# Earlier head splits and shared statistics copies in the second attention half

### Which function is being tuned?

```python
# three groups, (window, dilation) = (128,1), (512,4), (2048,16); 16 heads of 64
for g, (window, dilation) in enumerate(DILATED_GROUPS):
    q = apply_rope(qkv[:, :, g, 0], cos, sin)
    k = apply_rope(qkv[:, :, g, 1], cos, sin)
    o, lse = dilated_window_attention(q, k, qkv[:, :, g, 2], dilation, window // dilation)
    ...
w_grp = softmax(stack(lses, axis=-1), axis=-1)
merged = einsum("bshg,bshgd->bshd", w_grp, o_all).reshape(B, S, D_MODEL)
h = h + merged @ w_o
```

### What was edited?

The high split of block `j` on ScalarE stood behind steps 2 and 6 of the second half, and the low split on VectorE behind steps 4 and 8; now they stand behind steps 1 and 9, and behind steps 2 and 10. In both halves ScalarE makes the copies of the near statistics for `t` 0 and 1, eight of the sixteen, behind its last exponentials and ahead of the weight split `hi(U_QKV + 7)`, and VectorE makes the other eight; a semaphore tells VectorE when ScalarE's are done.

```diff
+        stat_copied = sem("stat_copied")
 ...
# ScalarE, attend(s)
-                    if s == 1 and u in (2, 6):
-                        heads_hi(u // 4)
+                    if s == 1 and u in (1, 9):
+                        heads_hi(u // 8)
+                for t in range(2):
+                    for r in range(NT):
+                        ins = act.activation(stat[32 * t:32 * t + 32, 0, r, :, :],
+                                             near_stat[32 * r:32 * r + 32, t, :, :], ACT.Copy)
+                ins.then_inc(stat_copied, 1)
                 hi(U_QKV + 7, s * 3 + 2)
                 act.wait_ge(gap_in, s + 1)
 ...
# VectorE, scales(s)
                 dve.wait_ge(expd, s * 64 + 64)
-                for t in range(NT):
+                for t in range(2, NT):
                     for r in range(NT):
                         last = dve.tensor_copy(stat[32 * t:32 * t + 32, 0, r, :, :],
                                                near_stat[32 * r:32 * r + 32, t, :, :])
                 after(last)
+                dve.wait_ge(stat_copied, s + 1)
 ...
# VectorE, attend(s)
                     probs_back(u, s)
-                    if s == 1 and u in (4, 8):
-                        heads_lo(u // 4 - 1)
+                    if s == 1 and u in (2, 10):
+                        heads_lo(u // 8)
```

### What does the profiler show before the change?

One profiled execution on the slowest core, in us unless ns is written; L12 is line 12 of the kernel. 1 busy time (PEld: TensorE's weight loads), 2 busy tenths in 40 slices (PEclk: granted clock), 3 DMA queues, 4 the chain that ended last, 5 costly groups with the idle time before them and its releaser, 6 DMA issues.

```text
span 1424.3 us, 20559 instructions
## 1 busy us (share of the span) xinstructions
PE 1354.9 (95%) x7135; PEld 1118.3 (79%) x7135; DVE 1005.6 (71%) x1350; ACT 787.0 (55%) x977; POOL 205.9 (14%) x309
## 2 busy tenths in 40 slices
PE   7999977999999999999999999999997799999995
PEld 6888866888888877888888788888776688888883
DVE  6656477999899996252558535344966799999998
ACT  5222253888888853533357252325724488888882
POOL 3000021111111302020200111120002111111131
PEclk9999987999999999999999999999998799999998
DMA  5238425999999964232210222231025699999994
GB/s 208 89 120 314 173 99 204 372 388 388 393 392 386 384 238 165 68 111 89 90 60 2 89 90 93 87 116 60 2 95 208 223 382 385 395 386 391 383 352 177
DMA packets 85089, 307.88 MB, mean 216 GB/s; under 512 B 12145, under 2 KB 12169, under 8 KB 68644
## 3 DMA queue, kind: packets, MB, share of 16 engines
q1 hardware_dynamic: 75936, 291.19, 55.0%
q0 software_dynamic: 8640, 15.86, 2.9%
q10 hardware_dynamic: 452, 0.02, 0.0%
HBM read 291.19 MB, written 31.46 MB: 227 GB/s over the span
## 4 chain that ended last, share of the span: by engine, by line
PE 87%; DVE 6%; issue 3%; ACT 2%; DMA 1%; POOLq 0%; SPq 0%; DVEq 0%; POOL 0%; ACTq 0%
PE ps L324 26%; PE ps L326 25%; PE ps L325 25%; PE ps L1853 2%; PE ps L1634 1%; PE ps L1836 1%; DVE probT L1428 1%; PE ps L1928 1%; PE ps L1535 1%; DMA x_rows<-hn_rows,tok_list 1%; DVE h L1210 1%; PE ps L1818 1%; ACT W_hi L725 1%; PE ps L1821 1%; PE ps L1649 1%
## 5 line engine op out<-in xcount | busy, mean ns | idle before, releaser
L324 PE MATMUL ps<-W_hi,xT_hi_all 128*128 128x512 f32 x1408 | 559.5, 397 | 3.3 <-DVE rope_b L1496 1.5
L326 PE MATMUL ps<-W_hi,xT_lo_all 128*128 128x512 f32 x1408 | 551.0, 391 | 0.0
L325 PE MATMUL ps<-W_lo,xT_hi_all 128*128 128x512 f32 x1408 | 549.2, 390 | 0.0
L1139 DVE TENSOR_TENSOR W_lo<-m_raw,W_hi 128x2048 fp32r<-128x2048 f32 x192 | 435.9, 2291 | 58.4 <-ACT W_hi L725 56.3
L725 ACT ACTIVATE W_hi<-m_raw 128x2048 fp32r<-128x2048 f32 x192 | 367.1, 1914 | 47.9 <-PE ps L326 47.5
L324 PEld LDWEIGHTS ps<-W_hi,xT_hi_all 128*128 128x128 f32 x1408 | 265.1, 188 | 63.8 <-issue 7.2
L326 PEld LDWEIGHTS ps<-W_hi,xT_lo_all 128*128 128x128 f32 x1408 | 264.9, 188 | 57.5
L325 PEld LDWEIGHTS ps<-W_lo,xT_hi_all 128*128 128x128 f32 x1408 | 265.5, 189 | 51.6
L680 ACT ACTIVATE W_hi<-raw,mix_gain 128x512 fp32r<-128x512 f32 x192 | 123.0, 712 | 290.7 <-issue 278.7
L954 DVE SCALAR_TENSOR_TENSOR W_lo<-raw,mix_gain,W_hi 128x512 fp32r<-128x512 f32 x192 | 132.5, 752 | 211.4 <-ACT W_hi L680 208.7
L646 POOL TENSOR_TENSOR qk_rot<-rope_a,rope_b 128x512 f32<-128x512 f32 x48 | 62.2, 1300 | 365.4 <-DVE rope_b L1496 365.4
(11 more groups left out here) (245 smaller groups left out, 1409.6 us busy)
## 6 DMA issues: line engine op xcount, KB each, us to landing
m_raw<-in_w_gate_dram SPq DMA_DIRECT2D x64, 1024.0 KB, 7.7
m_raw<-in_w_up_dram SPq DMA_DIRECT2D x64, 1024.0 KB, 8.4
m_raw<-in_w_down_dram SPq DMA_DIRECT2D x64, 1024.0 KB, 7.4
raw<-in_attn_w_qkv_dram SPq DMA_DIRECT2D x36, 1024.0 KB, 5.0
raw<-in_conv_w_in_dram SPq DMA_DIRECT2D x12, 1024.0 KB, 5.2
y_rows<-zero_rows SPq DMA_DIRECT2D x2, 4096.0 KB, 17.4
y_pick<-y_rows SPq DMA_DIRECT2D x16, 512.0 KB, 7.4
raw<-in_conv_w_out_dram SPq DMA_DIRECT2D x4, 1024.0 KB, 7.6
```

The costliest lines, as they stand in the source:

```text
L324: pe.matmul(o, a_hi, b_hi, start=first, stop=False)
L325: pe.matmul(o, a_hi, b_lo, start=False, stop=False)
L326: return pe.matmul(o, a_lo, b_hi, start=False, stop=last)
L1139: dve.tensor_tensor(MW_lo[c % MSPLIT][:, :, :], m_raw[c % MRAW][:, :, :], MW_hi[c % MSPLIT][:, :, :].bitcast(F), ALU.subtract).then_inc(s[ ...
```

### How fast was the old version?

| what | value |
|---|---|
| time, median of 3 runs | 1426.92 us (1425.71 to 1427.56) |
| time of the profiled execution, its span | 1426.11 us, 1424.3 us |
| busy over the span: TensorE, VectorE, ScalarE | 95%, 71%, 55% |
| granted clock of TensorE, 988 to 1038 us | 1.00 |
| busy from 988 to 1038 us: TensorE, VectorE, ScalarE | 46.48, 44.42, 38.70 us of 50.00 |
| second half: the exponential of the gaps on ScalarE, L888 | starts at 1036.62, takes 0.26 us; the next instruction starts at 1036.78; ScalarE idle for 3.10 us before it |
| second half: the high split of a head block on ScalarE, L872 | 1.04 us |
| first half: TensorE's L1790 | starts at 783.30, with no wait before it |

### Did it help?

New time over old: 0.9986, so close to no change.

| | before | after |
|---|---|---|
| median of 22 runs each | 1426.55 us | 1424.73 us |
| ratio after to before | | 0.9986, 95% interval 0.9980 to 0.9993 |
| time of the profiled execution | 1426.11 us | 1425.84 us |
| its span | 1424.3 us | 1424.1 us |

The ratio stands for 2.0 us less (0.0014 of 1426.55), with an interval from 1.0 to 2.9 us; the two medians are 1.8 us apart. Two of the 22 executions after were slow, at 1538.77 and 7362.39 us, and the ratio is that of the fast ones.

A forecast was written before the change was run, and what follows sets the result against it. The prediction took TensorE's hand-overs with VectorE in the second attention half, and its wait for the scales, as the bound. Copies 1.42 plus splits 0.6 gave 2.0 us, so 1426.92 - 2.0 = 1424.9 us, range 1423.4 to 1426.4 us.

The forecast's parts named there:

- the term of the copies: End of second half: eight statistics copies fewer on VectorE bring the scales 1.42 us sooner, covered by TensorE's 1.56 us wait.
- that of the splits: Second-half steps: low splits ahead of VectorE's 0.62 us wait gain about 0.3 us each, both about 0.6 us.
- ScalarE's price for them: Ahead of a weight split, ScalarE pays eight small copies at about 0.17 us each, 1.4 us.
- The slack: ScalarE's 3.10 us idle before the exponential of the gaps, 1.68 left once the gaps come 1.42 sooner; copies just fit.
- The comparison with the first half: Steps 9 to 13 take 11.61 us without a split, 12.39 in the second half, so one low split costs 0.78 us.
- The high splits on ScalarE: ScalarE's 1.04 us splits delay exponentials TensorE needs more than a microsecond later, so they should cost nothing.
- That the gain would reach the end: Behind the second half, projections and experts keep TensorE busy at 1.00 of its clock, so time saved should reach the end.
- In the first half nothing was to be gained: In the first attention half TensorE does not wait for the scales, so the copies gain nothing there.
- The way to a slower kernel: ScalarE's copies take about 0.5 us each: 3.9 us, 0.8 over its idle 3.10; with the splits' 0.6, 1427.1 us.

### Why was the prediction right, and which of its terms were off?

The time forecast was 1424.9 us, a gain of 2.0 us; measured were 1424.73 us and a ratio of 0.9986 (0.9980 to 0.9993), which is also 2.0 us. That the sum came out so near is in part luck: the term of the copies was 0.18 us too large, that of the splits 0.20 us too small. The main cause is that TensorE waits less for VectorE in two places of the second attention half: 1.24 us less from the end of the steps to the first spreading of the scales (7.89 to 6.65 us), as VectorE makes eight small copies in place of sixteen, and 0.80 us less in the steps (39.97 to 39.17 us), as VectorE's part of the head splits, the low splits, now stands ahead of a wait of VectorE's. With only the shared copies these two stretches took 6.63 and 39.95 us, with only the moved splits 7.90 and 39.17: the parts are independent and add up.

**The copies, forecast 1.42 us, measured 1.24 (1.26 alone).** The mechanism held: VectorE's 2.84 us fell to 1.44, and TensorE's wait of 1.56 us was long enough to turn most of it into time; 0.32 us of it is left. The term was 0.18 us too large. VectorE's own saving is 1.40 us; TensorE took 3.32 us from the turn of the scales to their spreading, where it took 3.27; and about 0.1 us went at the start of the copies: they began 2.51 us after the last group of transposed copies began (1034.13 - 1031.62), where it was 2.41 before (1033.26 - 1030.85). Why was not tried.

**ScalarE's price for them, forecast 1.4 us, measured 1.80 (1032.39 to 1034.19).** This was the step that was mis-sized most. It took the pitch of one 0.26 us exponential of 64 elements, 0.17 us, for that of a copy of 16 elements. That exponential overlaps the instruction behind it by 0.10 us; a copy takes 0.21 us and the next one starts 0.22 us after it, without an overlap. The slack was said to be 1.68 us, less than 1.80. It still cost nothing that shows in the second half, as VectorE had the gaps (the differences of statistics whose exponential ScalarE takes next) ready only 1.29 us sooner, counted from TensorE's first output matmul (2.17 us behind it before, 0.88 after), which left 1.81 us: ScalarE ended its weight split at about 1036.10, and VectorE had the gaps ready at 1036.06. That is luck. Had the gaps come 1.42 us sooner, ScalarE would by this sum have held the gain at 3.10 - 1.80 = 1.30 us (an estimate from these rows). With twelve copies on ScalarE (2.67 us) the stretch behind the steps rose from 6.65 to 7.42 us, so eight was the last number that fitted or close to it.

The Trainium skill's page "VectorE: DVE Perf Modes", section "The TRN2 errata — SBUF-src ops pay a fixed extra latency per instruction", says that VectorE and ScalarE pay a fixed cost for each instruction that reads SBUF, so that many small tiles pay it many times. This trace agrees: a copy of 32 x 16 elements took 0.21 us on ScalarE (median of 16) and 0.17 us on VectorE, where tensor_tensor instructions on 128 x 32 and 128 x 64 elements in SBUF took 0.19 and 0.22 us; and a ScalarE copy of 128 x 512 elements, though from PSUM, took 0.57 to 0.59. So it is the number of the copies that is shared out between the engines, hardly their bytes.

**The moved splits, forecast 0.6 us, measured 0.80.** The comparison with the first half was the right base. That half has no splits and needs 38.35 us from the copies of step 2 (739.28) to TensorE's first matmul behind the steps (777.63). Two splits made it 39.97 before, 0.81 us each (0.78 by the forecast's rows), and 39.17 after, 0.41 each. The forecast was 0.5 each, from 1.13 less the wait of 0.62 us. What it missed is that a wait costs a little more than its recorded idle time, as without one the copies start while the last 0.08 us instruction of the masks still runs: from the first mask of step 4 to the copies of step 3 it was 1.82 us before (995.65 to 997.47) and 1.11 us with the split ahead of it (998.35 to 999.46), so 0.71 us of the split were hidden, not 0.62. That this wait is what hides it was shown from the other side: with the low splits one step later, behind the wait, the steps took 39.93 us again.

**The high splits on ScalarE, forecast to cost nothing.** That held. Moved alone they left the steps at 39.94 us, and in the kernels before and after, the steps in which ScalarE makes a high split and VectorE no low one take 3.01 or 3.02 us, as the same steps of the first half do, within 0.01 us.

**That the gain would reach the end.** From the first spreading on, the kernels took 382.0 us before and 382.3 after, and 381.8 to 382.5 in the five kernels of the experiments, at a granted clock of 1.00 through the output projection. Nothing was given back that stands out from this scatter, but some tenths of a microsecond could be: the three kernels with eight copies on ScalarE have 382.3 to 382.5, the four others 381.8 to 382.1. The forecast's reason, that TensorE is kept busy at 1.00 of its clock from there on, holds only to about 1087 us; from 1087 to 1424 us its granted clock is 0.94 and it is busy for 303.45 of 337.00 us before and 303.69 after, with one wait for a DMA, of 8.1 us before and 7.5 after. In the first half nothing was to be gained, as TensorE has 24 matmuls ahead of the turn of the scales; after the change it still comes to that turn (784.86) without a wait, though ScalarE's late exponential makes VectorE wait 0.86 us there.

**The way to a slower kernel** that was feared, copies of 0.5 us each on ScalarE, did not come about; but it was the right place to look, since at 0.22 us the slack was used up.

### What carries over to other kernels?

When a stretch of fine-grained hand-overs has a twin without the extra work, the difference of the two is the price of that work where it stands, and an idle stretch of the engine just behind a possible new place is what can be taken off that price. Ask for each place what is queued behind the delayed instruction on the third engine, too: one step later the same split lost its 0.8 us through ScalarE's order. And when a chain of tiny instructions is shared with another engine, size them by the pitch of equally small ones on that engine and count how much of its slack they use; the best share is where both arrive together.

### What did the runs show of the hardware?

A single profiled execution can hide a gain of 2 us. At the start of the program there is a stretch in which TensorE's matmuls of 512 columns come every 0.43 us, then they come every 0.23 us, and the length of that stretch differs. Windows of the kernel with only the shared copies:

```profile
16.00:20.00 4.00, 3.09 (x8) 2.42 (x9) 3.36 (x6) 3.82 (x8) 1.30 (x2) 0.56 0.77 283
20.00:24.00 4.00, 4.00 (x12) 3.11 (x11) 3.65 (x16) 3.45 (x5) 3.04 (x10) 0.59 0.57 192
```

Its granted clock was 0.56 and 0.59 there, where the kernel before had 0.76 and 0.81, a mean of stretches at 1.2 GHz and at 2.4 GHz: with only the shared copies it was 0.50 from 17.2 to 23.3 us, and 1.00 behind that. TensorE's projection began at nearly the same time in both (17.18 and 17.16 us), and had 20 matmuls in these 8 us, not 26; 6 matmuls at 0.23 us are 1.4 us. That kernel came to step 2 at 996.15 us, the one before at 994.45. All kernels with eight copies on ScalarE came to it late (996.0 to 996.2 us), that with twelve did not (994.89), each in one profiled execution; whether chance or the program's layout is behind it was not tried. The Trainium skill's page "TensorE: Matmul & The Clock Gate", section "What's actually happening", says that the number of matmuls at the low clock varies from run to run of the same kernel; no two profiles of one kernel here show that.
